# Expert passes of 80 token columns instead of 96, and products of constants in TensorE's waits

**Profile.** One profiled execution on the slowest core, in us unless ns is written; L12 is line 12 of the kernel. 1 busy time (PEld: TensorE's weight loads), 2 busy tenths in 40 slices (PEclk: granted clock), 3 DMA queues, 4 the chain that ended last, 5 costly groups with the idle time before them and its releaser, 6 DMA issues.

```text
span 1622.9 us, 47440 instructions
## 1 busy us (share of the span) xinstructions
PE 1528.7 (94%) x21652; PEld 1181.2 (73%) x21652; DVE 612.1 (38%) x951; ACT 247.3 (15%) x516; POOL 114.2 (7%) x180
## 2 busy tenths in 40 slices
PE   5989999999999999999999994999999999999986
PEld 2147445656876488999984442699999999999973
DVE  4755666554029864766622137100100000010015
ACT  2011000000014554212101012200010000001002
POOL 0002222221000011112100000000000000000000
PEclk9989999999999996999969996999999999999988
DMA  9989999997130010000035715099999999999921
GB/s 358 423 304 390 331 341 331 371 352 244 52 130 1 1 58 2 4 4 4 4 120 208 268 40 207 22 373 369 379 400 399 389 392 398 401 380 401 400 110 52
DMA packets 95978, 381.98 MB, mean 235 GB/s; under 512 B 12946, under 2 KB 45969, under 8 KB 66817
## 3 DMA queue, kind: packets, MB, share of 16 engines
q1 hardware_dynamic: 77266, 313.25, 49.4%
q0 software_dynamic: 18432, 67.12, 11.2%
q10 hardware_dynamic: 176, 0.05, 0.0%
HBM read 378.26 MB, written 2.13 MB: 234 GB/s over the span
## 4 chain that ended last, share of the span: by engine, by line
PE 88%; DVE 5%; DMA 4%; issue 2%; ACT 1%; SPq 0%; DVEq 0%; ACTq 0%
PE bank L2099 21%; PE bank L1603 18%; PE bank L1786 11%; PE bank L2130 10%; PE bank L1977 6%; PE bank L1606 3%; DMA arena<-in_mod_w_dram 3%; PE bank L2074 2%; PE bank L2154 2%; PE bank L1572 2%; PE bank L1714 1%; PE bank L1659 1%; PE bank L1679 1%; PE bank L1756 1%; PE bank L1793 1%
## 5 line engine op out<-in xcount | busy, mean ns | idle before, releaser
L2099 PE MATMUL bank<-arena 128*64 128x96 f32 x8192 | 345.0, 245 | 4.2 <-issue 2.1
L2099 PEld LDWEIGHTS bank<-arena 128*64 128x64 f32 x8192 | 342.7, 136 | 4.9 <-issue 4.9
L1603 PE MATMUL bank<-arena 128*128 128x256 f32 (+2 forms) x928 | 298.4, 483 | 1.3 <-ACT arena L726 1.3
L1603 PEld LDWEIGHTS bank<-arena 128*128 128x128 f32 (+1 forms) x928 | 175.6, 189 | 123.3 <-issue 108.9
L1786 PEld LDWEIGHTS bank<-arena 64*64 64x64 f32 x5952 | 202.5, 146 | 21.7 <-issue 11.1
L1786 PE MATMUL bank<-arena 64*64 64x32 f32 (+2 forms) x5952 | 207.8, 231 | 9.9 <-DVE arena L1324 3.7
L1037 DVE SCALAR_TENSOR_TENSOR arena<-arena 128x1024 f32<-128x1024 f32 x128 | 164.1, 1286 | 103.2 <-DMA arena<-in_mod_w_dram 102.7
L1498 DVE TENSOR_TENSOR arena<-arena,bank 128x192 f32<-128x192 f32 x32 | 11.3, 354 | 458.4 <-ACT arena L973 458.4
L2130 PE MATMUL bank<-arena 128*64 128x96 f32 x4096 | 172.3, 246 | 1.1 <-issue 1.1
L2130 PEld LDWEIGHTS bank<-arena 128*64 128x64 f32 x4096 | 170.2, 137 | 1.5 <-issue 1.5
L1977 PE MATMUL bank<-arena 128*128 128x512 f32 x256 | 112.3, 596 | 0.0
(11 more groups left out here) (309 smaller groups left out, 1082.9 us busy)
## 6 DMA issues: line engine op xcount, KB each, us to landing
arena<-in_exp_w_dram SPq DMA_DIRECT2D x192, 1024.0 KB, 6.8
arena<-in_mod_w_dram POOLq DMA_DIRECT2D x128, 512.0 KB, 6.4
arena<-in_mod_w_dram SPq DMA_DIRECT2D x16, 2048.0 KB, 10.2
arena<-in_w_in_dram SPq DMA_DIRECT2D x15, 2048.0 KB, 18.2
arena<-in_w_out_dram SPq DMA_DIRECT2D x12, 768.0 KB, 6.8
arena<-parked_rows SPq DMA_DIRECT2D x1, 4096.0 KB, 15.7
arena<-in_w_out_dram SPq DMA_DIRECT2D x4, 1024.0 KB, 4.9
arena<-in_mla_w_uq_dram SPq DMA_DIRECT2D x1, 3072.0 KB, 10.0
```

The source lines that it names most:

```text
L1603: last = nc.tensor.matmul(bank[n % 8][0:w, 0:t1 - t0], wring[g % 3][:, k, j:j + w], xT[:, k, t0:t1], start=(k == 0), stop=(k == KT - 1))
L2099: last = nc.tensor.matmul(bank[2 * (f // 2) + w][q, (f % 2) * WIN:(f % 2 + 1) * WIN], ering[(2 * (k // 4) + w) % 6][:, k % 4, f * P:(f + 1 ...
```

**Starting point.**

- time, median of 3 runs: 1620.97 us (1616.18 to 1625.24)
- profiled execution: its own time / span of the trace: 1624.59 us / 1622.9 us
- mean granted TensorE clock: 0.959
- TensorE busy: products / weight loads: 1528.7 us (94%) / 1181.2 us (73%)
- VectorE / ScalarE / GpSimd busy: 612.1 / 247.3 / 114.2 us
- moved from and to HBM: 378.26 MB read, 2.13 MB written, 234 GB/s over the span
- first and last product of L2099 begin: 1048.2 us, 1552.3 us
- share of L2099 and L2130 in the chain that ended last: 21% and 10%
- expert weights: transfers, median from issue to landing: 192 of 1024 KB, 6.8 us

**Reference program.**

```python
def rwkv7_scan(r, w, k, v, kk, a, state0):
    def step(S, inp):
        r_t, w_t, k_t, v_t, kk_t, a_t = inp
        sa = jnp.einsum('bhvk,bhk->bhv', S, -kk_t)
        S = (S * w_t[:, :, None, :] + sa[..., None] * (kk_t * a_t)[:, :, None, :]
             + v_t[..., None] * k_t[:, :, None, :])
        return S, jnp.einsum('bhvk,bhk->bhv', S, r_t)
...
def moe(u, router_w, router_b, w1, w3, w2):      # u: 256 tokens x 2048; w1, w3: 16 x 2048 x 512; w2: 16 x 512 x 2048
    s = jax.nn.sigmoid((u @ router_w).astype(jnp.float32))
    sb = s + router_b
...                                               # the best of 4 groups, then the best 2 of its 4 experts
    wts = sel / jnp.sum(sel, -1, keepdims=True) * ROUTE_SCALE
    gates = jnp.sum(jax.nn.one_hot(idx, N_EXPERTS, dtype=jnp.float32) * wts[..., None], -2).astype(u.dtype)
    out = jnp.zeros_like(u)
    for e in range(N_EXPERTS):
        hdn = jax.nn.silu(u @ w1[e]) * (u @ w3[e])
        out = out + gates[..., e:e + 1] * (hdn @ w2[e])
    return out
```

**Modification.** WIN goes from 96 to 80 and ROUNDS from 3 to 4, so that 4 windows still cover 256 tokens; the table of window starts gets one more row (`mid2`). In the mixer's first and last batch two products of the constants `ident` and `ones`, of 128 columns, are put behind each slot, into the bank of the next item, once that bank is free. In the routing 4, 2 and 3 products of `ident` with 512 columns of `ub` are put into a bank that nothing reads: ahead of the first wait, after the new step `grouped`, and ahead of the wait for `onehot`.

```diff
--- before.py
+++ after.py
@@ -34,7 +34,7 @@
 C_HEADS, C_KD, C_VD = 4, 64, 128
 C_W = C_HEADS * C_VD
 N_EXPERTS, N_GROUPS, D_EXPERT = 16, 4, 512
-WIN, ROUNDS = 96, 3
+WIN, ROUNDS = 80, 4
 ROUTE_SCALE = 2.5
 ALPHA = 2 ** 0.25
 LN_EPS, RWKV_GN_EPS, KK_EPS = 1e-5, 64e-5, 1e-12
@@ -79,7 +79,7 @@
     "vector": ("vst_zero", "acc_zero", "c_silu", "cond", "vecs", "mod_t", "rms_sq", "cq_norm", "ckv_norm",
                "kr_ready", "wad_shift", "gd_shift", "kk_sq", "ret_qk", "ret_silu", "folded", "rw_prep0", "rw_prep", "shifted",
                "ret_normed",
-               "u_ready0", "u_half", "u_ready", "ln1_done", "selected", "onehot", "hot_gates"),
+               "u_ready0", "u_half", "u_ready", "ln1_done", "grouped", "selected", "onehot", "hot_gates"),
     "gpsimd": ("pads", "rw_zero", "ret_done", "xg_pad"),
     "scalar": ("c_sig", "wad_tanh", "ret_gate", "gd_sig", "logits_out", "scored"),
     "tensor": ("mod", "kr_rot", "logits", "logits_t", "ranks"),
@@ -450,6 +450,7 @@
             return split(small[:, rt0 + 288 + 8 * i:rt0 + 288 + 8 * (i + 1)], 2, 4)
         cnt, off, base, late, mid = (small[:, 400 + 16 * i:416 + 16 * i] for i in range(5))
         excl = split(small[:, 480:512], 2, N_EXPERTS)
+        mid2 = small[:, 384:400]
         pair_at = [small[:, 512 + 2 * i:514 + 2 * i] for i in range(2)]
         gate = [small[:, 516 + 2 * i:518 + 2 * i] for i in range(2)]
         nmean, dev, lnsum = small[:, 522:524], small[:, 524:526], small[:, 528:536]
@@ -1438,7 +1439,7 @@
                 V(nc.vector.tensor_tensor(split(t1[:, tt], 4, 4), split(t1[:, tt], 4, 4), bc(n_b[:, tt], 4, 2),
                                           ALU.add))
             first_best(t1, oh1, iota16, 16, t2)
-            V(nc.vector.tensor_scalar(t2, oh1, -1e30, None, ALU.mult))
+            V(nc.vector.tensor_scalar(t2, oh1, -1e30, None, ALU.mult), "grouped")
             V(nc.vector.tensor_tensor(t1, t1, t2, ALU.add))
             first_best(t1, oh2, iota16, 16, t2)
             V(nc.vector.tensor_tensor(t1, oh1, oh2, ALU.add), "selected")
@@ -1463,17 +1464,22 @@
 
             nc.vector.tensor_scalar(late, cnt, float(WIN), None, ALU.is_gt)
             nc.vector.tensor_scalar(mid, off, float(WIN - PAIRS), None, ALU.add)
+            nc.vector.tensor_scalar(mid2, off, float(2 * WIN - PAIRS), None, ALU.add)
             V(nc.vector.tensor_scalar(base, base, float(-WIN - PAIRS), None, ALU.add))
-            V(nc.vector.tensor_tensor(mid, mid, base, ALU.min))
-            V(nc.vector.tensor_tensor(mid, late, mid, ALU.mult))
+            nc.vector.tensor_tensor(mid, mid, base, ALU.min)
+            V(nc.vector.tensor_tensor(mid2, mid2, base, ALU.min))
+            nc.vector.tensor_tensor(mid, late, mid, ALU.mult)
+            V(nc.vector.tensor_tensor(mid2, late, mid2, ALU.mult))
             V(nc.vector.tensor_tensor(late, late, base, ALU.mult))
             nc.vector.tensor_scalar(mid, mid, float(PAIRS), None, ALU.add)
+            nc.vector.tensor_scalar(mid2, mid2, float(PAIRS), None, ALU.add)
             V(nc.vector.tensor_scalar(late, late, float(PAIRS), None, ALU.add))
             V(nc.vector.tensor_reduce(most, cnt, AX.X, ALU.max))
             nc.vector.tensor_copy(starts[:, 0:N_EXPERTS], off[0:1, :])
             nc.vector.tensor_copy(starts[:, N_EXPERTS:2 * N_EXPERTS], mid[0:1, :])
-            nc.vector.tensor_copy(starts[:, 2 * N_EXPERTS:3 * N_EXPERTS], late[0:1, :])
-            V(nc.vector.tensor_copy(starts[:, 3 * N_EXPERTS:], most[0:1, :]))
+            nc.vector.tensor_copy(starts[:, 2 * N_EXPERTS:3 * N_EXPERTS], mid2[0:1, :])
+            nc.vector.tensor_copy(starts[:, 3 * N_EXPERTS:4 * N_EXPERTS], late[0:1, :])
+            V(nc.vector.tensor_copy(starts[:, 4 * N_EXPERTS:], most[0:1, :]))
 
             for tt in range(LT):
                 at_ = [pair_at[i][:, tt:tt + 1] for i in range(2)]
@@ -1924,6 +1930,18 @@
                 last.then_inc(sem("v_t"), 1)
             pe.wait_ge(sem("v_t_out"), TT)
 
+            def idle(n, nxt):
+
+                if nxt < len(items):
+                    _, _, engine, count = items[nxt - 2]
+                    pe.wait_ge(sem(f"rw_item_{engine}"), count)
+                    for _ in range(n):
+                        nc.tensor.matmul(bank[nxt % 2][:, 0:P], ident, ones, start=True, stop=True)
+
+            def items_until(it, slot):
+
+                return 1 + max(n for (i, k), ns in slots.items() if (i, k) <= (it, slot) for n in ns)
+
             def filler(it, slot):
 
                 m = 2 * (it - 1) + slot // 3
@@ -1940,6 +1958,8 @@
                     pe.wait_ge(sem("rw_feat"), it + 2)
                 for n in slots.get((it, slot), ()):
                     item(n)
+                if it in (0, NB - 1) and slot < 9:
+                    idle(2, items_until(it, slot))
 
             for it in range(NB):
                 d = batches[it][0]
@@ -2056,7 +2076,15 @@
                                            lgT[0:N_EXPERTS, tt * P:(tt + 1) * P], ident[0:N_EXPERTS, 0:N_EXPERTS])
             last.then_inc(step("logits_t")[0], 1)
 
+            def busy(n):
+
+                for _ in range(n):
+                    nc.tensor.matmul(bank[7][:, :], ident, ub[:, 1, 0:BANK], start=True, stop=True)
+
+            busy(4)
             pe.wait_ge(sem("route_in"), 16)
+            pe.wait_ge(*step("grouped"))
+            busy(2)
             pe.wait_ge(*step("selected"))
             sel = rt(3)
             nc.tensor.matmul(bank[6][:, 0:16], before, sel[:, 0], start=True, stop=True, skip_group_check=True)
@@ -2066,6 +2094,7 @@
             nc.tensor.matmul(bank[6][:, 32:48], ones, sel[:, 1], start=False, stop=True,
                              skip_group_check=True).then_inc(step("ranks")[0], 1)
 
+            busy(3)
             pe.wait_ge(*step("onehot"))
             for k in range(KT):
                 if k >= 4:
```

**Predicted.** The prediction took TensorE's streaming and the weight transfers, lying close together, to bound the expert stage, with transfers the bound after the change. It summed 1621 - 40 (stage) - 5 (products of constants) = 1576 us, range 1558 to 1602.

**Effect.** Change in run time: -2.4%.

The kernel with the change takes 1581.09 us (median of 4 runs, 1573.15 to 1587.62), the kernel before in the same comparison 1623.11 us (1616.18 to 1625.72). The ratio is 0.976, with a 95% interval from 0.9725 to 0.9795: 42 us less. The profiled execution took 1577.35 us, with a span of 1575.7 us and a mean granted clock of 0.969 (before 0.959). Of the 13 executions of the kernel before that the experiments are compared with, one took 5504 us and is left out as slow.

A forecast was written before the change was run, and what follows sets the result against it.

The forecast's parts named there:

- TensorE's work shrinks by 16/96, 86 us, but that can't be had in full: Expert stage: 80 columns cut TensorE's work from 517 to 431 us, but transfers let only about 40 us come off.
- The transfers run at about 418 GB/s once they bind: Expert stage: weight transfers become the bound at about 418 GB/s, 2.51 us per 1 MB piece; at 396 GB/s about 15 us gain.
- The stage takes 472 us: Expert stage: 186 pieces x 2.51 = 467 us, plus some 5 us for the first release and the last piece.
- TensorE will wait a little at every piece, and the clock does not fall: Expert stage: TensorE waits briefly at each piece; its clock stays full, as in a stretch where it was 91% busy.
- Products of constants give 4 us in the mixer and 1 us in the routing: First batch, last batch and gather's start, at clock 0.50 to 0.52: earlier full clock wins 4 us in mixer, 1 in routing.
- 40 + 5 = 45 us: Whole kernel: about 40 us off the expert stage plus 5 us from products of constants, 1621 down to 1576 us.
- One expert might have more than 80 tokens: Expert stage: three later rounds would run, 48 more passes at about 30 us, kernel about 3010 us; slower overall given 0.06.

**Why the prediction was right, and which terms were off.**

The main cause of the measured gain is the expert stage: with 80 instead of 96 columns TensorE's own work fell below the time that the expert weights need to come in, so the stage became nearly as long as its transfers. It went from 514.6 to 478.7 us, 36 us of the 47 us between the two profiled executions. Four numbers show it: with all bytes the stage takes 514.6 us at 96 columns and 478.7 us at 80; with half of the bytes of each transfer it takes 510.6 us and 431.2 us. Each is one execution. A second one with 96 columns and all bytes took 512.2 us, a second one with 80 columns 484.6 us, so the stage gave 28 to 36 us of the 42 us between the medians. The rest lies ahead of the stage and behind it and differs from execution to execution. The smaller window without any product of constants took 1583.1 us against 1622.8 us, ratio 0.977 (0.974 to 0.980).

**TensorE's work shrinks by 16/96, 86 us, but that can't be had in full.** Right. Left to itself TensorE makes a recorded product in 34.9 ns instead of 41.5 ns, and the stage would have fallen by 79 us (510.6 to 431.2 us, both with half of the bytes). Of that 36 us arrived.

**The transfers run at about 418 GB/s once they bind.** Right: 421 GB/s over 300 us. The kernel before showed 396 GB/s, which looked like nearly the whole rate with its share of 0.97. What told the two apart was a stretch of 10 us of the kernel before in which TensorE stood idle for 0.87 us and the rate was 426 GB/s. The profile names no releaser for that idle time; with 96 columns and half of the bytes of each transfer it is gone, so it depended on the transfers. The Trainium skill, "DMA: Bandwidth & Descriptors", section "Bandwidth", gives 425 GB/s as measured for 16 MB issued from GpSimd by one core whose neighbour is idle, and 435 GB/s as the fabric's ceiling. The 421 GB/s here, with pieces of 1 MB issued from SyncE one behind the other, lie 1% below the first.

**The stage takes 472 us.** The size of one term was off: it took 478.7 us. The sum gave 5 us to the first release and the last piece and the full rate to all between. In fact the first 70 us of the stage ran at 314, 374 and 391 GB/s, and at 418 GB/s the bytes of that stretch would have come in 9 us less. With 80 columns and no product of constants the same stretch ran at 312, 344 and 337 GB/s, and the stage took 484.6 us; why these two executions differ is open. The ring is full when the stage begins, so slots come free one by one at TensorE's pace; that this is the reason was not tested. In the kernel before, the transfers also ran below their later rate there (306, 347 and 358 GB/s in the same three stretches, 393 GB/s from 1200 to 1500 us).

**TensorE will wait a little at every piece, and the clock does not fall.** This step of the mechanism missed, without harm to the sum. In the steady part the wait is in one place: TensorE runs through the first six pieces of an expert in 13.9 us without a wait, and then waits 2.6 us for the pair that could be issued only when slots 0 and 1 were free. The prediction took it that the clock stays full from a stretch in which TensorE was 91% busy. But behind such a wait it falls from 1.00 to 0.50, in six of the stage's experts, from 1177 us on in every second one:

```profile
1177.00:1179.00 2.00, 1.80 (x28) 1.83 (x30) 0.00 (x0) 0.00 (x0) 0.00 (x0) 0.50 0.99 414
1179.00:1181.00 2.00, 2.00 (x48) 2.00 (x46) 0.00 (x0) 0.00 (x0) 0.00 (x0) 0.73 1.04 434
```

The 128 recorded products behind the wait took 6.0 instead of 4.7 us, in later experts up to 6.3 us. The mean clock of the stage's middle was 0.97, and the transfers still ran at 421 GB/s. A round with such a fall in it took some 31.3 us and the next one 28.4 us, together 59.7 us, and 24 pieces at 421 GB/s take 59.8 us: TensorE had time to spare and made the loss good in the next expert.

**Products of constants give 4 us in the mixer and 1 us in the routing.** The 5 us lie inside the measured interval, but the places were wrong. With 96 columns and these products alone the kernel took 1614.6 us against 1622.8 us, ratio 0.995 (0.993 to 0.997): 8 us, with an interval from 4 to 12 us. By place the six profiles (three kernels with the added products, three without) show the following.

- In the first batch they gave nothing, and once they cost 8 us. In two profiles with them the full clock came back at about 641 us instead of 655 us, but the work that ends the batch began 31.7 and 31.8 us after the batch's products at about 621 us, against 31.7 us in all three without them: the added products had eaten the gain. In the third (80 columns and half of the bytes of each transfer) the full clock came back only at about 657 us, and the same stretch took 39.6 us.
- In the routing they gave nothing. From the router's first product to the gather's first it took 28.2 to 29.1 us with them and 27.7 to 29.0 us without, and to the first product of the experts 60.4 to 62.7 us with them and 60.2 to 61.6 us without. The gather's first 5 us ran at a granted clock of 0.50, 0.50 and 0.69 with them, and of 0.55, 0.58 and 0.64 without.
- In the last batch the clock was full in all three profiles with them and in one of three without. The kernels with a full clock there began the output projection 8 to 11 us earlier (841.4, 843.1 and 844.2 us against 851.8 and 852.0 us), but for the one that had lost 8 us in the first batch and began it at 850.8 us. So they seem to make likely what otherwise happens in some executions.
- Behind the experts the kernels with them took 54.3 to 56.6 us, those without 57.0 to 60.0 us; the last section shows where.

With three profiles of each kind this division is a reading, not a proof. That the added products help as a whole is shown by the ten executions with 96 columns.

**40 + 5 = 45 us.** Measured were 42 us, with an interval from 33 to 45 us. The sum comes out near because its slips offset each other in part: from 515 to 472 us it is 43 and not 40 us, the stage gave 36 us or less, and the parts outside it gave more than 5 us (11 us between the two profiled executions). The forecast of 1576 us also started from 1621 us, where the kernel before took 1623.1 us in the comparison. The two parts measured alone, 39.6 and 8.1 us, sum to 48 us; the intervals of some 5 and 4 us about them leave open whether the parts hinder each other.

**One expert might have more than 80 tokens.** It did not happen: 8192 products with w1 and w3 and 4096 with w2 are recorded, which are those of 16 passes. The danger was real and could not be read from the trace, since the number of tokens of the fullest expert stands in no row.

**What to carry to other kernels.**

Where two resources are within a few per cent of each other, the gain of easing one is the gap to the other, and the other's true rate has to be read where it alone holds things up, not where it shows as nearly full. To see which one binds, halve the other: here half of the bytes gave 4.0 us at 96 columns and 47.5 us at 80. By this account still fewer columns would bring nothing once the transfers bind (not run). Products that only keep an engine busy can cost more than they give, as the first batch shows; and an event that comes in some executions only, such as the clock in a short stage, must not be priced from one pair of profiles.

**What the runs showed of the hardware that was not expected.**

Streaming fewer columns paid in nearly full proportion down to 80: where the transfers did not bind, recorded products on alternating halves of 64 columns came every 41.5 ns at 96 columns and every 34.9 ns at 80, a factor of 0.84 for 0.83 of the columns. A time of 34.9 ns was reached although a load of a 128x64 block of float32 weights is recorded for each.

Behind the experts, after the first three recorded products of the transposes, TensorE stood still for 2.2 to 2.4 us with no releaser in the profile, in the three kernels without products of constants, and not in the three with them. From the chain that ended last of the kernel before, and of the one with 80 columns and no products of constants:

```profile
1568.33 2.43 issue
```

```profile
1527.37 2.20 issue
```

This is most of the 3.4 us by which the part behind the experts became shorter with the change. The products of constants run long before it, but they shift the code behind them. The traces show transfers of 16 KB on the queue that the profile calls instruction in this stretch, three in each kernel. In the kernel before they lie at about 1564.8, 1567.8 and 1571.6 us, and TensorE goes on at 1567.4 and 1570.8 us, each time some 2.6 to 3.0 us after one of them. In the kernel after they lie at about 1520.7, 1523.9 and 1533.0 us; TensorE goes on at 1523.5 us and has no second wait. That points to the loading of instructions; no run tested it.
